# Key and value projections set between the query rotations, and a second buffer for the recurrence's input and convolved tile

## The edit

The recurrence gets a second `xrp` (in `kcT`, which is free then) and a second `xc` (in `vc`), used in turn. VectorE convolves tile j+1 ahead of the rest of tile j. ScalarE copies `xr` of tile j+1 right behind the gelu of tile j, and that gelu now waits for `y_ready` of tile j-1, since the gelu's result has one buffer still. On TensorE the six key/value projections, the four rotations, `pec` and the two key turns are interleaved, each on banks given by name; VectorE's and ScalarE's lists follow that order. Two weight units change places in the loads (s1 ahead of s0).

```diff
+        xr_in = (xrp, freek[:, 0:571])
+        xr_out = (xc, freev[:, 0:T])
...
-            units += [(l, "kv", n) for n in ("s0", "s1", "w0", "c0", "c1")]
+            units += [(l, "kv", n) for n in ("s1", "s0", "w0", "c0", "c1")]
...
-                            i = mm(pst[:, pairs[v][h], 0:TH], wbd[:, v, j, :], xc[:, hs(h)], True, True)
+                            i = mm(pst[:, pairs[v][h], 0:TH], wbd[:, v, j, :], xr_out[j % 2][:, hs(h)], True, True)
...
-                for g in range(GR):
-                    b = take((l, "rot", g), "pair")
+                def turn_queries(g, banks):
+                    key = (l, "rot", g)
+                    claim(key, banks)
+                    S.bank_of[key] = banks[0]
...
+                project_rows("s1", (0, 1))
+                project_rows("w1", (2, 3))
+                turn_queries(0, (4, 5))
+                turn_queries(1, (6, 7))
+                project_rows("s0", (0, 1))
+                turn_queries(2, (2, 3))
+                turn_queries(3, (4, 5))
+                project_rows("w0", (6, 7))
+                b = take((l, "pec"), "one")
+                pe.wait_ge(sem("pe_row_copied"), after("pe_row_copied", l))
+                for v in range(2):
+                    i = mm(pst[:, b, v:v + 1], sm_row[:, v * P:(v + 1) * P], ones[0:1, 0:1], True, True)
+                i.then_inc(sem("pe_summed"), up("pe_summed", l))
+                project_rows("c0", (0, 1))
+                turn_keys("s", (2, 3))
+                project_rows("c1", (6, 7))
+                turn_keys("w", (2, 3))
...
-                for j in range(RJ):
+                def copy_xr(j):
+                    xrp = xr_in[j % 2]
                     ac.wait_ge(sem("projected"), after("projected", (l, "xr", j)))
                     b0, b1 = psk((l, "xr", j))
                     if j == 0:
                         ac.wait_ge(sem("h_ready"), after("h_ready", (l, 0, KT - 1, 1)))
-                    else:
-                        ac.wait_ge(sem("y_ready"), after("y_ready", (l, j - 1)))
+                    elif j > 1:
+                        ac.wait_ge(sem("y_ready"), after("y_ready", (l, j - 2)))
                     a(act(xrp[:, 3:3 + TH], pst[:, b0, 0:TH], ACT.Copy))
                     a(act(xrp[:, 3 + TH:3 + SEQ], pst[:, b1, 0:SEQ - TH], ACT.Copy))
                     xs = xrp[:, 3 + SEQ:].rearrange("p (b c) -> p b c", b=DB)
                     act(xs[:, :, 3:7], pst[:, b1, SEQ - TH:TH].rearrange("p (b c) -> p b c", b=DB), ACT.Copy).then_inc(sem("xr_copied"), up("xr_copied", (l, j), frees=[("psum", (l, "xr", j))]))
                     ac.wait_ge(sem("xr_copied"), now("xr_copied"))
+
+                copy_xr(0)
+                for j in range(RJ):
                     ac.wait_ge(sem("projected"), after("projected", (l, "gate", j)))
                     if l:
                         ac.wait_ge(sem("states_stored"), after("states_stored", l - 1))
+                    if j:
+                        ac.wait_ge(sem("y_ready"), after("y_ready", (l, j - 1)))
                     for src, dst in spread((l, "gate", j), gR):
                         act(dst, src, ACT.Gelu_apprx_tanh).then_inc(sem("gate_ready"), up("gate_ready", (l, j), frees=[("psum", (l, "gate", j))]))
                     ac.wait_ge(sem("gate_ready"), now("gate_ready"))
+                    if j + 1 < RJ:
+                        copy_xr(j + 1)
...
-                    ac.wait_ge(sem("k_turned"), after("k_turned", (l, n)))
-                    b = psk((l, "kT", n))
-                    act(kT[n], flat(b, T), ACT.Copy).then_inc(sem("kT_copied"), up("kT_copied", (l, n), frees=[("psum", (l, "kT", n))]))
-                    ac.wait_ge(sem("kT_copied"), now("kT_copied"))
+                    if n[0] == "c":
+                        kn = "sw"[v]
+                        ac.wait_ge(sem("k_turned"), after("k_turned", (l, kn)))
+                        bk = psk((l, "kT", kn))
+                        act(kT[kn], flat(bk, T), ACT.Copy).then_inc(sem("kT_copied"), up("kT_copied", (l, kn), frees=[("psum", (l, "kT", kn))]))
+                        ac.wait_ge(sem("kT_copied"), now("kT_copied"))
...
-                for j in range(RJ):
+                def convolve(j):
+                    xrp, xc = xr_in[j % 2], xr_out[j % 2]
...
+                convolve(0)
+                for j in range(RJ):
+                    if j + 1 < RJ:
+                        convolve(j + 1)
+                    xc = xr_out[j % 2]
...
-                for u in us[0:2]:
-                    turn_chunks(u)
...
+
+                turn_chunks(us[0])
+                rope_queries(0)
+                rope_queries(1)
+                turn_chunks(us[1])
+                rope_keys("s")
+                rope_queries(2)
+                rope_queries(3)
+                ve.wait_ge(sem("pe_summed"), after("pe_summed", l))
+                b = psk((l, "pec"))
+                tt(sm[:, 140:142], pst[:, b, 0:2], par[:, P_B1:P_B1 + 2], ALU.add).then_inc(sem("b1_ready"), up("b1_ready", l, frees=[("psum", (l, "pec"))]))
+                ve.wait_ge(sem("b1_ready"), now("b1_ready"))
+                rope_keys("w")
+                ve.wait_ge(sem("ov2_zeroed"), after("ov2_zeroed", l))
```

More of the change, by code:

```diff
@@ L769, in _, with project_rows @@
                 recurrence(3, late)
-                for g in range(GR):
-                    b = take((l, "rot", g), "pair")
+                def turn_queries(g, banks):
+                    key = (l, "rot", g)
+                    claim(key, banks)
+                    S.bank_of[key] = banks[0]
                     pe.wait_ge(sem("q_copied"), after("q_copied", (l, g)))
                     for h in range(2):
[L774 to L782, removed]
+                        i = mm(pst[:, banks[h], 0:TH], rot, qcT[:, g, hs(h)], True, True)
+                    i.then_inc(sem("projected"), up("projected", key))
+                def project_rows(n, banks):
+                    key = (l, "kv", n)
+                    claim(key, banks)
+                    b = S.bank_of[key] = banks[0]
                     if n == "w1":
@@ L788, in _ @@
                                 i = mm(o, hT[:, k, t0:t0 + m], wvg[:, k, :], k == 0, k == KT - 1)
-                        i.then_inc(sem("projected"), up("projected", (l, "kv", n)))
-                        continue
-                    w = weights((l, "kv", n))
+                        i.then_inc(sem("projected"), up("projected", key))
+                        return
+                    w = weights(key)
                     for t, (t0, m) in enumerate(TT):
@@ L794, in _, with turn_keys @@
                             i = mm(flat(b, 640)[0:m, t * P:(t + 1) * P], hT[:, k, t0:t0 + m], w[:, k, :], k == 0, k == KT - 1)
-                    i.then_inc(sem("projected"), up("projected", (l, "kv", n), frees=[("w", unit_no[l, "kv", n])]))
-                for n in "sw":
-                    b = take((l, "kT", n), "wide")
+                    i.then_inc(sem("projected"), up("projected", key, frees=[("w", unit_no[key])]))
+                def turn_keys(n, banks):
+                    key = (l, "kT", n)
+                    claim(key, banks)
+                    b = S.bank_of[key] = banks[0]
                     pe.wait_ge(sem("k_roped"), after("k_roped", (l, n)))
@@ L1682, in _, with rope_queries @@
                 t1, t2 = sS[:, 0:T], sS[:, T:2 * T]
-                for g in range(GR):
+                def rope_queries(g):
                     ve.wait_ge(sem("projected"), after("projected", (l, "rot", g)))
@@ L1690, in _, with rope_keys @@
                     ve.wait_ge(sem("q_roped"), now("q_roped"))
[L1691 to L1701, removed]
-                            ve.wait_ge(sem("qbd_built" if (h, c, g) == (1, 1, 3) else "vector_step"), now("qbd_built" if (h, c, g) == (1, 1, 3) else "vector_step"))
-                for n in "sw":
+                def rope_keys(n):
                     ve.wait_ge(sem("projected"), after("projected", (l, "kv", n + "0")))
@@ L1721, in _ @@
                         ve.wait_ge(sem("k_roped" if nt == 1 else "vector_step"), now("k_roped" if nt == 1 else "vector_step"))
+                turn_chunks(us[0])
[11 more added lines that the diff above has]
+                ve.wait_ge(sem("ov2_zeroed"), after("ov2_zeroed", l))
+                for h in range(2):
+                    for c, q in ((0, qcT), (1, qrT)):
+                        hr = slice(h * HD, (h + 1) * HD)
+                        for g in range(GR):
+                            dst = qbd[hr, c, :, h * 16 + 4 * g:h * 16 + 4 * g + 4]
+                            cp(dst, q[hr, g, SEQ:T].rearrange("p (b t) -> p b t", b=DB)).then_inc(sem("qbd_built" if (h, c, g) == (1, 1, 3) else "vector_step"), up("qbd_built" if (h, c, g) == (1, 1, 3) else "vector_step", l if (h, c, g) == (1, 1, 3) else None))
+                            ve.wait_ge(sem("qbd_built" if (h, c, g) == (1, 1, 3) else "vector_step"), now("qbd_built" if (h, c, g) == (1, 1, 3) else "vector_step"))
```

## The computation

```
def _mixer_prompt(h, lp):
    xr, gate, q, kvc, kvs, kvw, gates = _project(h, lp['w_in'])     # one matmul, split by columns
    y_rnn, rg_conv, rg_h = _rglru(xr, gate, ...)
    q_r = _rope(q, pos)
    kc = _compress(kvc[:, :, 0], ...)                               # compressed branch
    kvs_rows = jnp.stack([_rope(kvs[:, :, 0], pos), kvs[:, :, 1]], axis=2)
    kvw_rows = jnp.stack([_rope(kvw[:, :, 0], pos), kvw[:, :, 1]], axis=2)
    ...                                                             # three attention branches, output projection

def _rglru(xr, gate, conv_prefix, h0, lp):
    xc, conv_state = _causal_dwconv(xr, conv_prefix, lp['rg_conv_w'], lp['rg_conv_b'])
    r = sigmoid(xb @ rg_wa + rg_ba);  i = sigmoid(xb @ rg_wx + rg_bx)   # xb: xc in 8 blocks
    log_a = RG_C * r * log_sigmoid(lp['rg_lambda'])
    a = exp(log_a);  b = sqrt(-expm1(2.0 * log_a)) * (i * xc)
    _, hseq = lax.associative_scan(comb, (a, b), axis=1)            # h[t] = a[t] h[t-1] + b[t]
    y = hseq * gelu(gate)
```

## Baseline

| | |
|---|---|
| profiled execution, its own time | 2363.93 us |
| its span (first to last instruction) | 2362.1 us |
| median of the runs | 2361.58 us |
| TensorE busy | 2182.7 us, 92% of the span |
| VectorE, ScalarE, GpSimd busy | 788.6, 444.2, 364.5 us |
| the chain that ended last, by engine | PE 83%, DVE 9%, ACT 3%, issue 2%, SPq 2% |

### Its profile

The page is one execution under the profiler, slowest core; times in us unless marked ns, Lnnn a source line. Parts: engine busy times, 40 slices in busy tenths (PEclk is TensorE's granted clock), DMA queues, the critical chain, the costliest instruction groups (busy, mean ns, idle before and its releaser), DMA issues.

```text
span 2362.1 us, 30283 instructions
## 1 busy us (share of the span) xinstructions
PE 2182.7 (92%) x12250; PEld 1751.5 (74%) x12250; DVE 788.6 (33%) x1649; ACT 444.2 (19%) x1014; POOL 364.5 (15%) x486
## 2 busy tenths in 40 slices
PE   7969997888999999999999699967899999999997
PEld 5748885555888888888887598845478888888886
DVE  3363234555231011111345613266524210111214
ACT  2330112223221011011224110132222111100111
POOL 2000212334210000000200002133331100000012
PEclk8988997879999999999999799968799999999998
DMA  9201533223352222222231044413402322222211
GB/s 272 72 0 45 172 111 139 108 108 84 120 132 72 72 72 72 72 72 72 59 77 31 1 136 143 144 79 143 117 1 72 89 72 72 72 72 73 74 41 43
DMA packets 246634, 205.22 MB, mean 87 GB/s; under 512 B 26808, under 2 KB 232352, under 8 KB 244064
## 3 DMA queue, kind: packets, MB, share of 16 engines
q1 hardware_dynamic: 231680, 126.13, 18.7%
q0 software_dynamic: 14816, 77.15, 9.0%
HBM read 197.09 MB, written 14.48 MB: 90 GB/s over the span
## 4 chain that ended last, share of the span: by engine, by line
PE 83%; DVE 9%; ACT 3%; issue 2%; SPq 2%; POOL 0%; DMA 0%; DVEq 0%; ACTq 0%
PE ps L375 69%; PE ps L495 5%; PE ps L496 5%; PE ps L556 2%; DVE ar L1872 1%; DVE ov L1655 1%; PE ps L544 1%; DVE ps L1818 1%; DVE ar L1601 1%; SPq L902 1%; ACT ov L1352 1%; DVE ov L1667 0%; ACT L1296 0%; DVE wr L1872 0%; PE ps L584 0%
## 5 line engine op out<-in xcount | busy, mean ns | idle before, releaser
L375 PE MATMUL ps<-hT,wr 128*128 128x272 f32 x2304 | 540.5, 395 | 6.5 <-DMA wr<-in_w_in 6.4
L375 PEld LDWEIGHTS ps<-hT,wr 128*128 128x128 f32 x2304 | 440.8, 191 | 99.1 <-DMA wr<-in_w_in 6.9
L375 PE MATMUL ps<-hT,ar 128*128 128x272 f32 x1792 | 417.5, 393 | 0.1
L375 PEld LDWEIGHTS ps<-hT,ar 128*128 128x128 f32 x1792 | 341.3, 190 | 71.2 <-issue 0.5
L375 PE MATMUL ps<-ov,wr 128*128 128x272 f32 x1024 | 240.8, 392 | 0.0
L375 PEld LDWEIGHTS ps<-ov,wr 128*128 128x128 f32 x1024 | 193.9, 190 | 39.5
L375 PE MATMUL ps<-ov,ar 128*128 128x272 f32 x768 | 180.1, 393 | 2.0 <-DVE hT L1860 2.0
L1984 DVE TENSOR_SCALAR ov<-ov,par 128x560 f32<-128x560 f32 x48 | 27.4, 571 | 458.1 <-ACT ov L1447 437.8
L375 PEld LDWEIGHTS ps<-ov,ar 128*128 128x128 f32 x768 | 145.5, 190 | 32.1 <-issue 2.4
L495 PE MATMUL ps<-ar,w 128*128 128x256 f32 (+1 forms) x576 | 166.1, 370 | 0.0
L496 PE MATMUL ps<-ar,w 128*128 128x256 f32 (+1 forms) x576 | 164.7, 367 | 0.0
(11 more groups left out here) (299 smaller groups left out, 2216.7 us busy)
## 6 DMA issues: line engine op xcount, KB each, us to landing
wr<-in_ffn_w_in SPq DMA_DIRECT2D x53, 512.0 KB, 3.7
ar<-in_ffn_w_in SPq DMA_DIRECT2D x43, 512.0 KB, 3.8
wr<-in_ffn_w_down SPq DMA_DIRECT2D x27, 512.0 KB, 4.1
ar<-in_ffn_w_down SPq DMA_DIRECT2D x21, 512.0 KB, 4.1
ar<-in_cache_win_kv POOLq DMA_DIRECT2D x4, 2048.0 KB, 8.2
out_s_win<-in_cache_win_kv SPq DMA_DIRECT2D x16, 508.0 KB, 7.6
wr<-in_w_in SPq DMA_DIRECT2D x14, 512.0 KB, 3.5
ar<-in_w_in SPq DMA_DIRECT2D x12, 512.0 KB, 3.5
```

The costliest lines, as they stand in the source:

```text
L375: mm = lambda o, a, b, st, sp: nc.tensor.matmul(o, a, b, start=st, stop=sp)
```

## A guess before measuring

TensorE, 83% of the chain, was taken to bound the kernel. Projections' 49.8 us plus second buffer's 13.6 us take 63.4 us off 2363.93 us, giving 2300.5; that execution stood 2.35 us above the median, hence 2298 us, range 2290 to 2312.

## Timing with the edit

Run time went down by 2.6%.

The changed kernel takes 2298.44 us (median of four runs, 2297.67 to 2298.65) where the kernel before takes 2361.34 us beside it (2356.75 to 2364.31). The ratio is 0.9735 with a 95% interval of 0.9718 to 0.9752: 63 us less. The forecast was 2298 us.

The account below looks back on a forecast made before the run.

Parts of the forecast that it names:

- The rotation's wait: TensorE before rotation 2: the 20.94 us wait for VectorE goes and work behind it runs at full clock, 24.9 us per layer.
- Nothing late next: Behind `recurrence(3)`: no new wait before s0, rotation 2 or `pec`; tightest is `pec`, with VectorE three microseconds ahead.
- beyond that each microsecond it is late costs one: VectorE before `pec`: past its three microseconds of slack, each microsecond of lateness costs one microsecond.
- The second buffer: Recurrence: ScalarE's step falls from 20.62 to 17.75 us, saving 6.8 us per layer, 13.6 us in two.
- The wait before `pe_row`: TensorE waits about 1.6 us for the copy of query 2, at no cost; chance 0.04 that it drops the clock, 2315 us.
- The other end of the range: `pe_row` and `recurrence(3)` at half clock: at most 8.7 us lost per layer, 17 in two.
- The most that could be gained: All TensorE waits and slow stretches here, 34.6 us per layer, 69 in two, given as the limit of the gain.
- Only the projections pay: Recurrence loop keeps its 20.6 us because of something unseen; only 49.8 us are gained, 2312 us; chance 0.09.
- The table switch: ScalarE's gelu table load costs 1.38 us more in three steps per layer, 8 us in all, 2306 us; chance 0.03.
- The gain was not given back: Behind the compressed branch: a later stage stands still until a transfer and the time stays 2361 us; chance 0.02.
- One sign of being wrong: Behind the compressed branch: the prediction would be wrong if the stages there get longer; no size given.
- The clock came back: From `recurrence(3)` to the compressed branch: TensorE's clock stays low, 130 us lost in two layers, 2428 us; chance 0.02.

Follow-up runs that it names:

- buffers only: Kernel before with only the second `xrp` and `xc` and the early convolution; lists behind the recurrence unchanged; 2348.33 us, ratio 0.9944.
- Vector load: Changed kernel with two unused 128 x 544 reciprocals added on VectorE ahead of the turning of the selected keys; 2314.54 us, ratio 0.9796.
- last waits: Changed kernel with `xr` of tiles 2 and 3 and query 2 copied earlier and banks exchanged, to remove TensorE's last three waits; 2293.71 us.
- projections only: Changed kernel with the recurrence's single buffers, and the convolution and `xr` copy back in their old places; 2314.02 us, ratio 0.9796.

## Looking back

### Why the prediction was right, and where it was not

**The rotation's wait.** Right in mechanism, a little low in size. Forecast 24.9 us per layer from `recurrence(3)` to the compressed branch; measured 92.00 - 65.82 = 26.2 us in layer 0 and 91.83 - 65.82 = 26.0 us in layer 1. Two terms were left out: `pec` also runs at full clock now (1.01 to 0.60 us), and the 0.32 us wait between the two key turns has gone (both in the rows of buffers only). The remaining half microsecond lies in the edges of the groups of rows.

**Nothing late next.** The places where a new wait could have stood (s0, rotation 2, `pec`) have none. VectorE had read rotation 3 at 190.87 us, 2.5 us ahead of `pec` at 193.38; forecast three. The row of that reading in the changed kernel:

```profile
190.15 0.72 DVE L1724 TENSOR_TENSOR ov<-ps,cst 128x544 f32<-128x544 f32 x1
```

Vector load showed that this is indeed the narrow place. The step "beyond that each microsecond it is late costs one" was too low: the lost clock made it 1.75 on average over a wait of 3.98 us. The prediction had read that very effect in the rows of the kernel before and did not put it into this sentence.

**The second buffer.** Forecast 6.8 us per layer, measured 66.79 - 59.76 = 7.03 us and 67.05 - 59.77 = 7.28 us, and 7.1 us when done alone. ScalarE's step was forecast at 17.75 us and is 17.74 and 17.67. The products run at 2.00 to 2.10 us: the waits for VectorE went, and the clock stayed up. The cover was as thin as forecast: TensorE's own step is 122.37 - 105.57 = 16.80 us, so the loop is still the slower one by some 0.9 us, and this comes out as the waits of 0.58 and 1.53 us.

**The wait before `pe_row`.** Forecast about 1.6 us and no cost; it is 1.53 and 1.52 us, and `pe_row` takes 7.15 us. The other end of the range, 8.7 us per layer, was far too wide: where the clock did fall it cost 1.3 to 1.7 us, since it stayed near the low level for less than half of `pe_row`.

**The sum.** The stretch shrank by 33.2 + 33.3 = 66.5 us where 63.4 was forecast. The other stages took 1.2 us back, so that the two profiled executions differ by 65.35 us. The forecast had taken 2.35 us off for the profiled execution of before standing above its median; the one of after stands at its median. So that 2298 was hit to half a microsecond is luck: a gain in the stretch forecast 3.1 us too small was made up by the 1.2 us of the other stages and by a deduction that the profiled execution of after did not need. Each of the two terms is good to 1.3 us per layer, their sum to 1.6 us.

**The most that could be gained.** The prediction added up all waits and slow rows to 34.6 us per layer and called this the most. It is not a bound: last waits took 158.79 - 122.31 = 36.5 us out of the stretch. The sum lacked `pec`, the wait between the key turns and the edges of the groups.

**The rivals.** "Only the projections pay" fell with buffers only (12.0 us below the 2360.31 us beside it) and projections only (2314 us, 15.6 us above the changed kernel). The table switch: the load takes 1.28 us from 121.08 on, and the gelu begins at 122.37, 0.01 us behind its end. The drain of about 1.38 us that the Trainium skill ("ScalarE: Activation LUTs", What ACT_TABLE_LOAD costs) adds to each switch does not show in these rows. The gain was not given back, since the longest waits behind the compressed branch are the same. One sign of being wrong did come by the letter: the stages behind the compressed branch of layer 1 are 2.4 us longer. That lies within what they differ by between executions (960.8 to 966.2 us), and its cause is open. The clock came back, since it is 1.00 from 148 to 215 us.

### What to carry to other kernels

Find the engine that the chain ends on, take the stretch where it waits, and put work there that is ready and needs none of what is late. Before that, sum what the waiting engine itself needs in the stretch: that floor (57.65 us here) says what a faster loop can still bring, and the same edit on VectorE, some 3 us per tile, was worth 14.4 us per layer far above it (2.8 us of them in the rotation's wait and 2.4 us in the clock behind it) and 2.1 us near it. When an edit adds a wait to TensorE, look in the trace for waits of that length and price the slow rows behind them as well.

### What the runs showed of the hardware

- The longer wait did not always cost more clock. Behind 3.98 us the granted clock was 0.50, 0.50 and 0.91 in three stretches of 3 us, and `pec` and c0 took 2.95 us more. Behind 2.18 us it was 0.59 and 0.84, behind 3.49 us 0.52 and 0.91, and `pe_row` took 1.66 and 1.29 us more. The cost went with how long the clock stayed low; what sets that is open.
- Behind a wait of 2.16 us the product took 3.45 us in layer 0 and 3.02 us in layer 1 of one execution (projections only), but the product and the projections behind it, up to the next wait, took 18.45 us both times (128.69 - 2.12 - 108.12 and 1257.63 - 1.69 - 1237.49). The changed kernel takes 16.80 us to the start of the next product. So the loss was the same; what differed is how much of it fell on the product, which stands in the loop.
- Stages that no edit touched, with the same instructions and the same three longest waits, differ by up to 5 us between executions (960.8 to 966.2 us), in TensorE's busy time.
